# Scale of the modulation ahead of its shift in the first stage of a transformer layer

**Profiler page.** The page is one execution under the profiler, slowest core; times in us unless marked ns, Lnnn a source line. Parts: engine busy times, 40 slices in busy tenths (PEclk is TensorE's granted clock), DMA queues, the critical chain, the costliest instruction groups (busy, mean ns, idle before and its releaser), DMA issues.

```text
span 1977.9 us, 32784 instructions; the slowest of 8 cores (1970.5 to 1977.9 us)
## 1 busy us (share of the span) xinstructions
PE 1808.6 (91%) x12284; PEld 987.0 (50%) x12284; DVE 846.3 (43%) x1419; ACT 602.1 (30%) x1225; POOL 177.3 (9%) x330
## 2 busy tenths in 40 slices
PE   0167999999999999998989999999999999999997
PEld 0154666575766566554444444444444444444443
DVE  2025664688888836665787000100100000023068
ACT  2025461566667646663346000000000000000000
POOL 2101010101010020100010100110000001000000
PEclk9978999999999999999999999999999999999999
DMA  9999643476846296649793695764554456775676
GB/s 194 167 207 214 129 95 75 71 124 105 154 75 99 44 155 102 98 77 213 235 180 117 107 149 86 123 105 71 107 85 65 68 82 111 160 155 116 120 196 208
DMA packets 67418, 249.38 MB, mean 126 GB/s; under 512 B 8032, under 2 KB 8512, under 8 KB 61888
## 3 DMA queue, kind: packets, MB, share of 16 engines
q0 software_dynamic: 46080, 167.79, 53.6%
q1 hardware_dynamic: 21184, 79.50, 12.5%
HBM read 391.91 MB, written 23.12 MB: 210 GB/s over the span
## 4 chain that ended last, share of the span: by engine, by line
PE 74%; DMA 12%; DVE 6%; issue 3%; ACT 3%; another core or an unknown queue 1%; SPq 1%; POOL 0%; DVEq 0%; ACTq 0%; POOLq 0%
PE pp_S L1241 15%; PE pp_ps L1241 15%; PE pp_ps L792 9%; PE pp_ps L788 8%; PE pp_S L1256 4%; PE pp_H L1256 4%; DMA sb_slot<-w_ada 4%; PE pp_ps L1256 3%; PE pp_S L788 2%; PE pp_S L792 2%; PE pp_H L959 2%; PE pp_S L947 2%; DMA sb_xb<-xs 2%; DMA sb_x1p<-xs 2%; DMA sb_half<-w_in 1%
## 5 line engine op out<-in xcount | busy, mean ns | idle before, releaser
L1241 PE MATMUL pp_S<-sb_h2T,sb_half 128*128 128x512 bf16 x1408 | 312.8, 380 | 6.6 <-ACT sb_h2T L1300 6.6
L1241 PE MATMUL pp_ps<-sb_h2T,sb_half 128*128 128x512 bf16 x1408 | 311.0, 379 | 0.0
L788 PE MATMUL pp_ps<-sb_hT,sb_half 128*128 128x512 bf16 x1104 | 254.8, 383 | 2.1 <-DVE sb_hT L1763 2.1
L1241 PEld LDWEIGHTS pp_S<-sb_h2T,sb_half 128*128 128x128 bf16 x1408 | 137.4, 98 | 171.8 <-issue 9.5
L1241 PEld LDWEIGHTS pp_ps<-sb_h2T,sb_half 128*128 128x128 bf16 x1408 | 136.9, 98 | 163.9
L788 PEld LDWEIGHTS pp_ps<-sb_hT,sb_half 128*128 128x128 bf16 x1104 | 104.9, 99 | 117.2 <-issue 6.8
L792 PE MATMUL pp_ps<-sb_half,sb_hT 128*128 128x256 bf16 x1344 | 160.2, 273 | 0.0
L2165 DVE TENSOR_TENSOR sb_actT<-sb_sgb,pp_S 128x512 bf16<-128x512 f32 x44 | 30.2, 687 | 261.4 <-PE pp_S L1241 261.4
L2165 DVE TENSOR_TENSOR sb_actT<-sb_sgb,pp_ps 128x512 bf16<-128x512 f32 x44 | 30.2, 687 | 260.9 <-PE pp_ps L1241 260.9
L792 PEld LDWEIGHTS pp_ps<-sb_half,sb_hT 128*128 128x128 bf16 x1344 | 128.6, 98 | 14.9
L1256 PE MATMUL pp_H<-sb_ringE,sb_actT 128*128 128x512 bf16 x528 | 129.5, 379 | 0.0
(11 more groups left out here) (212 smaller groups left out, 2352.8 us busy)
## 6 DMA issues: line engine op xcount, KB each, us to landing
sb_half<-w_f POOLq DMA_DIRECT2D x88, 512.0 KB, 12.7
sb_slot<-w_ada POOLq DMA_DIRECT2D x64, 512.0 KB, 16.4
sb_half<-w_in POOLq DMA_DIRECT2D x64, 512.0 KB, 16.1
sb_ringE<-w_f POOLq DMA_DIRECT2D x44, 512.0 KB, 10.1
sb_xb<-xs SPq DMA_DIRECT2D x16, 1024.0 KB, 18.7
sb_slot<-w_o POOLq DMA_DIRECT2D x20, 512.0 KB, 20.6
sb_adaR<-w_adam POOLq DMA_DIRECT2D x16, 512.0 KB, 10.2
sb_x1p<-xs SPq DMA_DIRECT2D x8, 1024.0 KB, 13.7
```

The source lines that it names most:

```text
L788: mm = pe.matmul(bank, w[:, kc, c0:c0 + 128], hT[tg][:, kc, :], start=kc == 0, stop=kc == 15)
L1241: mm = pe.matmul(ps[b_ + part], slot8[2 * i + part][:, kc, c0:c0 + 128], h2T[:, kc, th_ * 512:(th_ + 1) * 512], start=kc == 0, stop=kc == 15)
```

**Old kernel.**

| What | Value |
|---|---|
| Time, median of 3 runs | 1975.0 us (1973.6 to 2113.27) |
| The profiled execution's own span, slowest core | 1977.9 us |
| TensorE busy over the span | 1808.6 us (91%) |
| VectorE, ScalarE busy | 846.3 us (43%), 602.1 us (30%) |
| TensorE's waits for `sb_slot<-w_ada`, to 420 us | 103.9 us in 8 waits |
| Last product of the modulation blocks starts | 122.01 us |
| First forget unit (history, rows 0 to 3) starts | 134.24 us |
| TensorE busy in 300 to 350 us, granted clock | 48.77 us, 1.00 |
| The same in 100 to 125 us | 7.74 us, 0.65 |

**Computes.**

```python
mod = c_act @ w_ada[layer] + b_ada[layer]           # 2048 x 12288
shift1, scale1, gate1, shift2, scale2, gate2 = split(mod, 6)
h = _layernorm(x) * (1.0 + scale1) + shift1
...
q_a, k_a, v_a, q_b, f_b, i_b, g_b = split(h @ w_in, ...)
# recurrence, chunkwise, along the whole sequence
f = lb + (1.0 - lb) * sigmoid(f_b)
S = diag(f) S + (1 - f) i^T
o = S^T q
# chunked attention over q_a, k_a, v_a, gated recurrence output, w_o, residual, SwiGLU
```

**Modification.** Every column of shift and scale is loaded as its own block of 128 columns into six buffers, the 16 of the scale first. The history rows are turned without waiting for any modulation and kept in float32 (`xq`); scaled copies of them, without shift, go to `hT` once the scale is there. All 32 value units and the four forget units of group 0 work on these. The 16 shift columns are loaded between the halves of `w_in`. The part that the shift contributes to the value units and to forget group 0 is computed from a copy of the shift as stationary operand (`shift_rows`) and added in the state products (`bIv`) and as a bias of the tanh (`fb`). `hT` is then written again with shift, for the other units. The steps on own rows, their loads and the loads of later weights move behind this. The attention gain is loaded later.

```diff
-HIST = (0, 1, 2, 1)
+F_HALF = (4, 5, 3, 5)
+
+STREAM = [("sc", c) for c in range(16)] + [("sh", c) for c in range(16)]
+SC_PARTS = ((0, 4), (4, 8), (8, 12), (12, 14), (14, 15), (15, 16))
+SH_PARTS = ((0, 3), (3, 6), (6, 9)) + tuple((c, c + 1) for c in range(9, 16))
...
+    xrow[14] = sb("xb8", RING + 40 * KB, [128, 2048], F32)
+    xrow[15] = xb[0]
+    xq = [sb("xq0", OT, [128, 4, 2048], F32), sb("xq1", HT + 32 * KB, [128, 4, 2048], F32)]
+    adaS = [sb("adaS%d" % i, W + i * 4 * KB, [128, 16, 128], BF16) for i in range(6)]
+    shb = sb("shb", W + 40 * KB, [128, 16, 128], BF16)
...
-    hrow = sb("hrow", W + 40 * KB, [128, 2048], BF16)
+    hkh = [sb("hkh%d" % i, RING + (32 + i * 2) * KB, [128, 2, 512], BF16) for i in range(2)]
+    hkt = [sb("hkt%d" % i, RING + (36 + i * 2) * KB, [128, 4, 256], BF16) for i in range(2)]
+    hisb = [sb("hisb%d" % i, W + (24 + i * 4) * KB, [128, 8, 256], BF16) for i in range(4)]
+    hrow = [sb("hrow0", W + 40 * KB, [128, 2048], BF16), sb("hrow1", MIX, [128, 2048], BF16)]
...
+        def load_s(*ns):
+            for n in ns:
+                if n >= 6:
+                    g.wait_ge(pe_mod.h, pe_mod.at(*STREAM[n - 6]))
+                kind, c = STREAM[n]
+                load(ada_in[n % 6], adaS[n % 6], w_ada1, (16 if kind == "sc" else 0) + c, n)
...
+        load_s(*range(16))
+        load_hi(0)
+        load_hi(1)
+        load_s(16, 17, 18)
+        load_hi(2)
+        load_s(19, 20, 21)
+        load_hi(3)
         load_hf(0)
-        load_hi(0)
-        g.wait_ge(x_in[7].h, x_in[7].at(7))
+        load_s(*range(22, 28))
         load_hf(1)
-        load_hi(1)
+        load_s(*range(28, 32))
         load_hf(2)
-        load_hi(2)
         load_k(0)
+        load_hf(3)
+        load_v(0)
         load_q(0)
-        load_hf(3)
-        load_hi(3)
-        load_ada(8)
-        load_v(0)
+        after("F", 3, 1, 1)
         g.memset(qz[0][0][64:128, :, :], 0.0)
         p_const.inc(g.memset(qz[0][1][0:64, :, :], 0.0), "qz", 0)
+        load_ada(8)
         load_k(1)
+        g.wait_ge(v_nk.h, v_nk.at("h", 3, 1))
...
+        for T in range(8):
             x_load(T)
-        s.wait_ge(hf_in[0].h, hf_in[0].at(0))
-        for T in range(4, 8):
-            x_load(T)
-        for d_, s_ in ((cmask, cmaskd), (gng_t, gng), (attn_t, attng)):
+        for d_, s_ in ((cmask, cmaskd), (gng_t, gng)):
             mconsts.inc(s.dma_start(out=d_[:], in_=s_), "all", by=16)
+        s.wait_ge(a_h.h, a_h.at("xc", 0, 14))
+        s.wait_ge(v_h.h, v_h.at("xc", 0, 15))
+        x_load(8)
+        x_load(9)
         s.wait_ge(a_mod.h, a_mod.at("T1"))
...
+        def mods(kind, lo, hi):
+
+            parts = SC_PARTS if kind == "sc" else SH_PARTS
+            was = parts.index((lo, hi))
+            if was > 0 or kind == "sh":
+                pe.wait_ge(v_mod.h, v_mod.at(*((kind, parts[was - 1][0]) if was > 0 else ("sc", 15))))
+            for c in range(lo, hi):
+                n = STREAM.index((kind, c))
+                pe.wait_ge(ada_in[n % 6].h, ada_in[n % 6].at(n))
+                col = c + (16 if kind == "sc" else 0)
                 for k in range(16):
-                    mm = pe.matmul(ps[7][:, col:col + 1], slot16[i][:, k, j * 128:(j + 1) * 128], c_act[:, k:k + 1], start=k == 0, stop=k == 15)
-            pe_unit.inc(mm, "A", nb)
-            if nb == 5:
-                for c in range(6):
-                    x_chunk(0, c, *range(4))
+                    mm = pe.matmul(ps[7][:, col:col + 1], adaS[n % 6][:, k, :], c_act[:, k:k + 1], start=k == 0, stop=k == 15)
+                pe_mod.inc(mm, kind, c)
+
+        def shift_rows(lo, hi):
+
+            once(v_mod, "shb", [p[0] for p in SH_PARTS if p[0] < hi][-1])
+            for c in range(lo, hi):
+                for gr in range(4):
+                    mm = pe.matmul(ps[4 + gr // 2][:, (gr % 2) * 256:(gr % 2 + 1) * 256], shb[:, c, :], slot8[gr][:, c, :], start=c == 0 and gr % 2 == 0, stop=c == 15, skip_group_check=True)
+            if hi == 16:
+                pe_mod.inc(mm, "I")
+            for c in range(lo, hi):
+                for hh in range(2):
+                    mm = pe.matmul(ps[6][:, hh:hh + 1], slot8[F_HALF[0]][:, c, hh * 128:(hh + 1) * 128], shb[:, c, 0:1], start=c == 0 and hh == 0, stop=c == 15, skip_group_check=True)
+            if hi == 16:
+                pe_mod.inc(mm, "F")
+
+        mods("sc", 0, 4)
+        for c in range(16):
+            x_chunk(0, c, *range(4))
+        mods("sc", 4, 8)
+        for c in range(16):
+            x_chunk(1, c, *range(4, 8))
+        for lo, hi in SC_PARTS[2:]:
+            mods("sc", lo, hi)
...
+                    pe.matmul(ps[4][:, hs], hkt[tg][:, t, hs], hisb[gr][:, 4 * tg + t, hs], start=t == 0, stop=False)
+                    mm = pe.matmul(ps[4][:, hs], hkt[tg][:, t, hs], bIv[:, gr, hs], start=False, stop=t == 3)
             pe_ds.inc(mm, "h", gr, tg)
...
+        for T in range(8):
+            unit("I", 0, T)
+        for T in range(8):
+            unit("I", 1, T)
+        for T in range(4):
+            unit("I", 2, T)
+        mods("sh", 0, 3)
+        for T in range(4, 8):
+            unit("I", 2, T)
+        for T in range(4):
+            unit("I", 3, T)
+        mods("sh", 3, 6)
+        for T in range(4, 8):
+            unit("I", 3, T)
+        unit("F", 0, 0, 0)
+        unit("F", 0, 0, 1)
+        mods("sh", 6, 9)
+        unit("F", 0, 1, 0)
+        unit("F", 0, 1, 1)
+        mods("sh", 9, 10)
+        shift_rows(0, 9)
+        for c in range(10, 16):
+            mods("sh", c, c + 1)
+            shift_rows(c - 1, c)
+        shift_rows(15, 16)
+
+        unit("F", 1, 0, 0)
+        pe.wait_ge(v_mod.h, v_mod.at("sh", 15))
         pe_tr.inc(pe.transpose(ps[7][0:32, 128:256], modfm[:, 0:32], ident_f[:]), "mod1")
+        unit("F", 1, 0, 1)
+        unit("F", 1, 1, 0)
+        k_tr(0, 0)
+        unit("F", 1, 1, 1)
+        unit("F", 2, 0, 0)
+        k_ds(0, 0)
+        k_tr(0, 1)
+        unit("F", 2, 0, 1)
+        k_ds(0, 1)
+        unit("F", 2, 1, 0)
+        unit("F", 2, 1, 1)
+        k_tr(1, 0)
+        unit("F", 3, 0, 0)
+        k_ds(1, 0)
+        k_tr(1, 1)
+        unit("F", 3, 0, 1)
+        ln_tr(8)
...
+        def x_turned(tg, c):
+            a.wait_ge(pe_tr.h, pe_tr.at("xc", tg, c))
+            a_h.inc(act(xq[tg][:, :, c * 128:(c + 1) * 128], ps[chunk_bank(tg, c)].rearrange("p (t u) -> p t u", t=4), AF.Copy), "xt", tg, c)
+
+        def x_scaled(c):
+            a.wait_ge(v_mod.h, v_mod.at("sc", [p[0] for p in SC_PARTS if p[0] <= c][-1]))
+            s_ = v_h if c % 2 == 1 else a_h
+            a.wait_ge(s_.h, s_.at("xt", 0, c))
+            a_h.inc(act(hT[0][:, c, :].rearrange("p (t u) -> p t u", t=4), xq[0][:, :, c * 128:(c + 1) * 128], AF.Identity, scale=modfm[:, 16 + c:17 + c]), "s", 0, c)
+
+        def x_shifted(c):
+            a.wait_ge(pe_unit.h, pe_unit.at("F", 0, 0, 1))
+            a.wait_ge(v_mod.h, v_mod.at("sh", [p[0] for p in SH_PARTS if p[0] <= c][-1]))
+            a_h.inc(act(hT[0][:, c, :].rearrange("p (t u) -> p t u", t=4), xq[0][:, :, c * 128:(c + 1) * 128], AF.Identity,
+                        scale=modfm[:, 16 + c:17 + c], bias=modfm[:, c:c + 1]), "xc", 0, c)
...
+        def col(kind, lo, hi):
+
+            v.wait_ge(pe_mod.h, pe_mod.at(kind, hi - 1))
+            o = 16 if kind == "sc" else 0
+            v_mod.inc(v.scalar_tensor_tensor(out=modfm[:, o + lo:o + hi], in0=ps[7][:, o + lo:o + hi], scalar=1.0 if kind == "sc" else 0.0,
+                                             in1=bada[:, o + lo:o + hi], op0=ALU.add, op1=ALU.add), kind, lo)
+            v.wait_ge(v_mod.h, v_mod.at(kind, lo))
+            if kind == "sh":
+                v_mod.inc(v.tensor_copy(out=shb[:, lo:hi, :], in_=modfm[:, lo:hi].unsqueeze(2).to_broadcast([128, hi - lo, 128])), "shb", lo)
+
...
+        col("sc", 0, 4)
+        for c in range(1, 16, 2):
+            x_turned(0, c)
+        for T in range(4, 8):
+            stats(T)
+            if T > 4:
+                neg_mean(T - 1)
+        neg_mean(7)
+        x_norm(5)
+        x_norm(7)
+        col("sc", 4, 8)
+        for c in range(1, 16, 2):
+            x_turned(1, c)
+        for lo, hi in SC_PARTS[2:]:
+            col("sc", lo, hi)
+            for c in range(0 if lo == 8 else lo, hi):
+                x_scaled(c)
+        for lo, hi in SH_PARTS[:4]:
+            col("sh", lo, hi)
+        todo = list(range(15))
+        for k, n in ((10, 5), (11, 3), (12, 2), (13, 2), (14, 2), (15, 1)):
+            for c in todo[:n]:
+                x_shifted(1, c)
+            todo = todo[n:]
+            col("sh", k, k + 1)
+        x_shifted(0, 15)
+        v.wait_ge(pe_mod.h, pe_mod.at("F"))
+        v_mod.inc(v.tensor_scalar(out=fb[:], in0=ps[6][:, 0:2], scalar1=0.5, scalar2=None, op0=ALU.mult), "F", 1)
+        x_shifted(1, 15)
+        v.wait_ge(pe_mod.h, pe_mod.at("I"))
+        for i in range(2):
```

(321 more changed lines are left out.)

104 lines of the change are left out of this document (31 added, 73 removed).

**Predicted.** DMA was taken to bound the kernel until 122 us, TensorE almost without gaps from 134 us. Attention 46 us earlier, less 4 for VectorE and 11 for a load stall, gives 31 us gain: 1944 us, range 1928 to 1964.

**Outcome.** The kernel now needs 1.2% more time.

The kernel became slower: 2000.3 us (median of 4 runs) against 1976.7 us (median of 4), ratio 1.0123 with a 95% interval of 1.0110 to 1.0137, or 24 us. The forecast was 1944 us.

What follows compares the result with a forecast made beforehand.

Steps and rivals of the forecast that it cites:

- The stream of shift columns: Before forget group 1: shift loads, not TensorE, set this point, ending near 188 us; TensorE idles some 15 us before it.
- The hole that it charged with 10 us: In the column loads: about 10 us lost where column 14 must wait for the turning of the second row block.
- It fits barely; I charge 4 us: From 188 us to the attention: VectorE's about 100 us fit beside TensorE's near 122 us, at a cost of 4 us.
- The load of K behind the last state product: At the attention start: block 8 and K wait until near 306 us, land about 325 us; first tile stalls about 11 us.
- A way in which it might end slower: After 188 us: shift columns wait behind value units, VectorE leads, attention at or after 361 us, 1980 us; slower by over 2% 0.06.
- 46 - 4 - 11 = 31 us: Whole kernel: attention 46 us earlier, less 4 us for VectorE and 11 us for the first attention tile's stall.

**Why the prediction was wrong.**

The measured loss has two causes of nearly the same size, both in the order of instructions. The first is the order of two loads. K of head group 1 stands in GpSimd's program behind the load of block 8, and that load waits for the last state product of the history. When the attention starts, at 358.8 us, its first projection unit finds no weights for 19.8 us, and the unit behind the wait takes 5.6 instead of 3.6 us. With K put first and nothing else changed, the ratio to before falls from 1.0123 to 1.0025. The second is two small steps of ScalarE, ahead of the tanh that TensorE waits for; with them moved and nothing else changed, the ratio falls to 1.0022. With both it is 0.9920. The forecast of 1944 us was missed by 56 us: the forget units of group 1 started 10 us later than it had them, the work from there to the attention took 35 us more, and the wait for K with its slow unit cost 11 us more.

- **The stream of shift columns: 10 us short, and not what set the point.** The prediction had the last shift column in near 188 us, the value units started near 100 us, and TensorE idle some 15 us at the end, as the stream and not TensorE would set this point. The last column landed at 192.5 us, the value units started at 107.6 us, and forget group 1 at 198.2 us. TensorE did not idle: from 107.6 to 182.8 us it was busy for 75.0 of 75.2 us, and the shift columns stood in order behind its value units, with GpSimd waiting up to 41.4 us for a product to free their buffers. Besides the 70 us of units that were counted, TensorE had the products of the shift with the weights, busy for 9.4 and 2.1 us, which the sum put at nothing. The hole that it charged with 10 us is there: the DMA engines carry nothing for about 13 us near 77 to 91 us, because six buffers for columns are freed only by products that stand behind the turning of rows 4 to 7. With the products of four columns moved ahead of it, on top of K first and the two small steps later, the attention came 7.6 us earlier and the ratio fell from 0.9920 to 0.9879.
- **The step that failed: "It fits barely; I charge 4 us".** The work left after the stream was counted per engine, 122 us on TensorE and 100 us on VectorE, and taken to run side by side. It took 160.6 us, from 198.2 to 358.8. The counts were fair: TensorE is busy for 126.9 us in the 162 us from 198 to 360, VectorE for 96.6 us. Neither engine was full; they waited for each other. ScalarE's program had the reciprocal deviations of rows 9 and 10 ahead of the tanh of forget groups 2 and 3. They needed statistics that VectorE took only after the steps on the row before, and TensorE stood 11.9 and 9.6 us until the tanh freed its PSUM banks. The shift row that came back from memory held VectorE for only 1.3 us of this. With these two small steps moved alone the attention started at 337.1 instead of 358.8 us and the ratio fell from 1.0123 to 1.0022. In before such deviations stood ahead of the next group's tanh too, and TensorE never waited for a tanh between 134 and 356 us: every forget group had eight value units between and behind its own, 14 us of work for TensorE in which the chain of tanh, logarithm, scan and exponential could run. The change took all value units away from there and left the forget groups back to back. The prediction counted these units as moved below the stream and did not ask what they had covered. That their leaving is what laid the order of ScalarE bare is read from the two programs and traces; no run put them back.
- **The load of K behind the last state product: right in mechanism, half in size.** It charged 11 us, the measured wait is 19.8 us with 2 us more for the slow unit behind it. It had the loads issued 8 us ahead of the attention. They were issued from 354.0 us, 4.8 us ahead of the attention, and K was there at 379.2 us, 25 us later and not 19 us as 3.1 MB at 166 GB/s would take. In these 25 us the DMA engines moved 138 GB/s on the mean. V and Q of head group 1 were issued at 360.8 us, before K had landed; what each of the two did to the landing was not tried.
- **The granted clock was left out.** After these waits TensorE runs a while at about half speed: a unit of 3.6 us took 6.5 us behind the wait of 9.6 us. (The Trainium skill, "TensorE: Matmul & The Clock Gate", part "The HAM clock gate", has the array at 1.2 GHz when idle and at 2.4 GHz when busy. The trace agrees, 6.47 against 3.62 us for the same unit.) From 228 to 275 us the mean granted clock was 0.75, with the two small steps moved 0.93. So each of the three long waits cost some 2 to 3 us more than it lasted.
- **A way in which it might end slower was named, with the wrong engine.** It had the shift columns waiting in order behind the value units, which they did, and then VectorE full and the attention at 361 us or later. The attention did start at 358.8 us, but with VectorE 60% busy, so it is luck that the start fell near 361 us.

The sum was 46 - 4 - 11 = 31 us of gain. In measured terms, the attention came 2.4 us late and the wait for K with the slow unit cost 22 us, 24 us of loss. With K put first, the two small steps moved and the hole closed, the attention starts at 329.2 us, 27 us earlier than in before, and the ratio is 0.9879, 24 us of gain. So the idea of the change is worth about three quarters of what was forecast, and its order of instructions gave that back and as much again. Still 142 us and not 122 pass from the first unit of forget group 1 (187.1 us) to the attention in that kernel. TensorE's waits there add up to about 19 us; the longest are one of 5.4 us for weights of a forget unit and one of 3.7 us for an own row from VectorE. Which of them matters was not tried.

**What to carry to other kernels.**

When independent work is moved from between the links of a chain to somewhere else, count what it covered where it was. Busy sums per engine say that two engines could fit side by side, not that they do; here all engines were about half idle at once. After such a move go through each in-order program and look for small steps or loads whose inputs are now late and that stand ahead of something urgent: two steps of half a microsecond cost 20 us here, one load 19 us. Here the wait of one load stopped the loads behind it on the same engine for 75.2 us, so it pays to order loads by when their place comes free, and not only by when they are needed.

**What the runs showed of the hardware that was not expected.**

A unit of 16 products of 512 columns that follows an idle stretch of TensorE of 10 to 20 us takes 5.6 to 6.5 us instead of 3.6 us, in after as in the kernel with only the two deviations moved (6.45 us behind a wait of 17.97 us). The length of the last wait does not decide it. In after the first forget unit of group 1 took 5.64 us behind a wait of only 1.91 us, and a K unit at 331.04 us took 5.78 us behind one of 1.71 us; before the latter, from 320 to 331 us, TensorE had been busy for 3.86 of 11 us, at a granted clock of 0.60. The granted clock of 355 to 385 us is 0.60 in after and 1.00 with K loaded first. The waits for the tanh and for K, over 100 us apart, added almost exactly when both were taken away: 0.0098 and 0.0101 alone, 0.0203 together.
